# Where the index weights are turned, the index dots are spaced and the latent root is spread in a sparse-attention selection stage

## The diff under test

The index weights are turned in job `a_idx` 1 (after its 17th matmul) instead of job `a_idx` 0 (after the 29th), into bank 6 instead of 3, and the turn waits for the second rotation of `a_keys` instead of the emptied `a_keys` banks. ScalarE scales them there later, and TensorE waits for that ahead of the first dot instead of ahead of `a_idx` 1. Six dots instead of five lie in each of `a_idx` 2 and 3, and the last six lie earlier. The latent root is spread to bank 5 inside `a_q` 0 instead of to bank 0 inside `a_qmem`; the latent norm moves from step (1, 4) to (2, 0) of VectorE's search. ScalarE copies the last queries ahead of the `a_uv` weight split, and loads its Exp table ahead of the `a_q` 1 split.

```diff
-        ROPES_AT = {(2, 8): (0, 2), (3, 2): (2, 4), (3, 9): (4, 6), (3, 13): (6, 8)}
+        ROPES_AT = {(2, 9): (0, 2), (3, 3): (2, 4), (3, 10): (4, 6), (3, 14): (6, 8)}
-        DOTS_AT = {("a_idx", 2): [(i, k, k + 1) for k, i in enumerate((10, 18, 27, 38, 46))],
-                   ("a_idx", 3): [(i, k + 5, k + 6) for k, i in enumerate((10, 18, 27, 38, 46))],
-                   ("a_kv", 0): [(8, 10, 11), (17, 11, 12), (30, 12, 14), (38, 14, 16), (46, 16, 18)],
-                   ("a_qmem", 0): [(6, 18, 20), (14, 20, 22), (22, 22, 24)]}
-        LATE_DOTS = 12
+        DOTS_AT = {("a_idx", 2): [(i, k, k + 1) for k, i in enumerate((9, 16, 24, 32, 40, 47))],
+                   ("a_idx", 3): [(i, k + 6, k + 7) for k, i in enumerate((9, 16, 24, 32, 40, 47))],
+                   ("a_kv", 0): [(8, 12, 13), (17, 13, 14), (30, 14, 16), (38, 16, 18), (46, 18, 20)],
+                   ("a_qmem", 0): [(4, 20, 22), (12, 22, 24)]}
+        LATE_DOTS = 14
 ...
             def turn_w_idx():
-                pe.wait_ge(*emptied("a_keys", 0))
+                pe.wait_ge(S["rope_ready"], 2)
 ...
-                    last = nc.tensor.transpose(banks[3][:, ...
+                    last = nc.tensor.transpose(banks[6][:, ...
 ...
             def kv_spread():
                 pe.wait_ge(S["rows_inverse"], HEADS + 4)
-                spread_rows(banks[0], square[:, 0, :], P).then_inc(S["rows_spread"], 1)
+                pe.wait_ge(S["relu_used"], 2 * len(DOTS))
+                spread_rows(banks[5], square[:, 0, :], P).then_inc(S["rows_spread"], 1)
 ...
                     pe.wait_ge(S["rope_ready"], 10 if k >= LATE_DOTS else 2 + t + 1)
+                    if k == 0:
+                        pe.wait_ge(S["w_idx_ready"], 1)
 ...
-            woven_job("a_idx", 0, {28: turn_w_idx})
-            pe.wait_ge(S["w_idx_ready"], 1)
-            woven_job("a_idx", 1, {})
+            woven_job("a_idx", 0, {})
+            woven_job("a_idx", 1, {16: turn_w_idx})
 ...
-                                    18: latent, 34: kv_spread})
-            pe.wait_ge(S["norm_ready"], TILES_BEFORE["kv"] + 2)
-            for j in range(4):
+                                    22: latent})
+            pe.wait_ge(S["root_ready"], NORM_NO["kv"] + 1)
+            woven_job("a_q", 0, {10: kv_spread})
+            for j in range(1, 4):
                 split_job(start_split("a_q", j), DT, 2 * P, h_parts, None)
 # ScalarE
-            act.wait_ge(S["w_idx_turned"], 1)
-            nc.scalar.activation(small[:, 0:TB * IDX_HEADS], banks[3][:, 0:TB * IDX_HEADS], ACT.Copy, ...)
 ...
-                if j:
-                    first, end = ((0, 10), (10, 20), (20, 36))[j - 1]
+                if j == 0:
+                    act.wait_ge(S["w_idx_turned"], 1)
+                    nc.scalar.activation(small[:, 0:TB * IDX_HEADS], banks[6][:, 0:TB * IDX_HEADS], ACT.Copy, ...)
+                else:
+                    first, end = ((0, 12), (12, 24), (24, 40))[j - 1]
 ...
+            nc.scalar.activation(small[:, 122:123], con("eps", 1), ACT.Sqrt)
+            relu(40, 44)
             split_job(slot_after(FIRST["a_kv"]))
-            nc.scalar.activation(small[:, 122:123], con("eps", 1), ACT.Sqrt)
-            relu(36, 40)
 ...
-            relu(40, 2 * len(DOTS))
+            relu(44, 2 * len(DOTS))
 ...
+            nc.scalar.activation(small[:, 124:125], con("zero", 1), ACT.Exp)
             split_job(slot_after(FIRST["a_qmem"]))
-            wait_norm(act, "kv")
-            for c in range(2):
-                nc.scalar.activation(kv_split[0][:, c, :], kv_low[:, c, :], ACT.Copy).then_inc(S["half_upper"], 1)
             for j in range(4):
-                split_job(slot_after(FIRST["a_q"] + j))
+                if j < 3:
+                    split_job(slot_after(FIRST["a_q"] + j))
 ...
                 partner_halves(rot_q(j), q_tiles[:, 2 * j:2 * j + 2, :], S[("rot_ready", "x_then_odd_rot_in")[j % 2]])
-            nc.scalar.activation(small[:, 124:125], con("zero", 1), ACT.Exp)
+                if j == 0:
+                    wait_norm(act, "kv")
+                    for c in range(2):
+                        nc.scalar.activation(kv_split[0][:, c, :], kv_low[:, c, :], ACT.Copy).then_inc(S["half_upper"], 1)
+            split_job(slot_after(FIRST["a_q"] + 3))
 # VectorE: weighted() in groups that follow the dots; the latent norm reads bank 5
-                    if (b, k) == (1, 4):
+                    if (b, k) == (2, 0):
                         latent_norm()
-                    if (b, k) == (1, 7):
+                    if (b, k) == (1, 10):
                         memory_queries()
 # GpSimd
-            lower_job("a_q", 1, 4)
-            for c in range(2):
-                ...   # lower part of the latent
+            lower_job("a_q", 1)
 ...
             lower_job("a_q", 2)
+            for c in range(2):
+                ...   # lower part of the latent
```

More of the change, by code:

```diff
@@ L1400, in turn_w_idx @@
             def turn_w_idx():
-                pe.wait_ge(*emptied("a_keys", 0))
+                pe.wait_ge(S["rope_ready"], 2)
                 for b in range(TB):
-                    last = nc.tensor.transpose(banks[3][:, b * IDX_HEADS:(b + 1) * IDX_HEADS], tile(8)[32:48, b * P:(b + 1) * P],
+                    last = nc.tensor.transpose(banks[6][:, b * IDX_HEADS:(b + 1) * IDX_HEADS], tile(8)[32:48, b * P:(b + 1) * P],
                                                cons[32:48, CON["ident"] + 32:CON["ident"] + 48])
@@ L2048, in _ @@
             partner_halves(rot_sin[:, 0, :], rot_cos[:, 0, :], S["rot_ready"])
-            act.wait_ge(S["w_idx_turned"], 1)
-            nc.scalar.activation(small[:, 0:TB * IDX_HEADS], banks[3][:, 0:TB * IDX_HEADS], ACT.Copy,
-                                 scale=(IDX_HEADS * 64) ** -0.5).then_inc(S["w_idx_ready"], 1)
             def relu(first, end):
@@ L2068, in _ @@
                 partner_rows(rot_sin, rot_cos)
-                if j:
-                    first, end = ((0, 10), (10, 20), (20, 36))[j - 1]
+                if j == 0:
+                    act.wait_ge(S["w_idx_turned"], 1)
+                    nc.scalar.activation(small[:, 0:TB * IDX_HEADS], banks[6][:, 0:TB * IDX_HEADS], ACT.Copy,
+                                         scale=(IDX_HEADS * 64) ** -0.5).then_inc(S["w_idx_ready"], 1)
+                else:
+                    first, end = ((0, 12), (12, 24), (24, 40))[j - 1]
                     relu(first, first + 2)
@@ L2631, in _ @@
             turned_tiles(1)
-            weighted(4, 10)
+            weighted(4, 12)
             scaled = index_tiles(2)
-            weighted(10, 14)
+            weighted(12, 16)
             dve.wait_ge(*scaled)
             turned_tiles(2)
-            weighted(14, 20)
+            weighted(16, 24)
             scaled = index_tiles(3)
-            weighted(20, 22)
+            weighted(24, 26)
             dve.wait_ge(*scaled)
             turned_tiles(3)
-            weighted(22, 36)
+            weighted(26, 40)
             scaled_job("a_kv", 0, [(kv_low[:, m, :], m, P) for m in range(2)])
-            weighted(36, 48)
+            weighted(40, 48)
             dve.wait_ge(S["root_ready"], NORM_NO["kv"] + 1)
@@ L2651, in latent_norm @@
                 for c in range(2):
-                    nc.vector.scalar_tensor_tensor(out=kv_low[:, c, :], in0=kv_low[:, c, :], scalar=col("kv_g", c), in1=banks[0][:],
+                    nc.vector.scalar_tensor_tensor(out=kv_low[:, c, :], in0=kv_low[:, c, :], scalar=col("kv_g", c), in1=banks[5][:],
                                                    op0=ALU.mult, op1=ALU.mult).then_inc(S["norm_ready"], 1)
@@ L2953, in _ @@
                 nc.gpsimd.tensor_tensor(diagonal, diagonal, con("after_fill"), ALU.add).then_inc(S["pool_tiles"], 1)
-            lower_job("a_q", 1, 4)
-            for c in range(2):
-                pool.wait_ge(S["half_upper"], KV_HALVES + c + 1)
-                nc.gpsimd.tensor_tensor(kv_split[1][:, c, :], kv_low[:, c, :], kv_split[0][:, c, :].bitcast(F32), ALU.subtract).then_inc(S["half_lower"], 1)
+            lower_job("a_q", 1)
             def scaled_queries(pair):
@@ L2973, in _ @@
             lower_job("a_q", 2)
+            for c in range(2):
+                pool.wait_ge(S["half_upper"], KV_HALVES + c + 1)
+                nc.gpsimd.tensor_tensor(kv_split[1][:, c, :], kv_low[:, c, :], kv_split[0][:, c, :].bitcast(F32), ALU.subtract).then_inc(S["half_lower"], 1)
             p, use = one("a_uk", 0)
```

## The program it belongs to

```python
q, c_kv, k_rope, q_idx, k_idx, w_idx, q_mem = split_cols(h @ w_in, A_SPLITS)   # 1024, 256, 32, 16*64, 64, 16, 256
q = apply_partial_rope(q.reshape(B, S, 8, 128), cos32, sin32)
k_rope = apply_partial_rope(k_rope[:, :, None, :], cos32, sin32)[:, :, 0]
c_kv = rmsnorm(c_kv, kv_norm)
q_idx = apply_partial_rope(q_idx.reshape(B, S, 16, 64), cos16, sin16)
k_idx = apply_partial_rope(k_idx[:, :, None, :], cos16, sin16)[:, :, 0]
w_idx = w_idx * (16 * 64) ** -0.5
dots = einsum('bqhd,bsd->bqhs', q_idx, k_idx)
score = einsum('bqhs,bqh->bqs', relu(dots), w_idx)          # causal, then the top 128 of each query
_, idx = lax.top_k(score, 128)
# attention over the chosen keys: keys from w_uk and k_rope, values from w_uv, both of c_kv
```

## Where the time went without the edit

| | before |
|---|---|
| time, median of 3 (lowest to highest) | 2098.21 us (2096.07 to 2098.29) |
| profiled execution: time, span | 2093.14 us, 2091.3 us |
| TensorE, VectorE, ScalarE, GpSimd busy in the span | 98%, 47%, 42%, 40% |
| granted TensorE clock | 0.999 |
| stretch 905.85 to 1000 us: TensorE, VectorE busy | 89.24, 70.58 of 94.15 us |
| stretch 1000 to 1040 us: TensorE, VectorE busy | 39.55, 37.96 of 40 us |
| stretch 1040 to 1062 us: TensorE, VectorE busy | 18.97, 21.14 of 22 us |

### Profiler output for the unedited kernel

One profiled execution on the slowest core, in us unless ns is written; L12 is line 12 of the kernel. 1 busy time (PEld: TensorE's weight loads), 2 busy tenths in 40 slices (PEclk: granted clock), 3 DMA queues, 4 the chain that ended last, 5 costly groups with the idle time before them and its releaser, 6 DMA issues.

```text
span 2091.3 us, 28597 instructions
## 1 busy us (share of the span) xinstructions
PE 2058.3 (98%) x10618; PEld 1735.0 (83%) x10618; DVE 989.1 (47%) x1909; ACT 885.9 (42%) x1307; POOL 840.8 (40%) x273
## 2 busy tenths in 40 slices
PE   9999999999999999999999999999999999999998
PEld 6888877788888888876878888888887688888887
DVE  4889688573411011376985344034323934431432
ACT  3355445363443122534366453233423954432332
POOL 3443432444344444443713443444443044444443
PEclk9999999999999999999999999999999999999999
DMA  9654311235233342332202433333432034324322
GB/s 370 244 183 127 102 61 61 90 98 181 67 103 92 101 118 79 97 108 66 79 24 64 113 100 89 112 102 97 143 86 74 2 96 120 101 79 122 101 73 88
DMA packets 304071, 220.15 MB, mean 105 GB/s; under 512 B 13584, under 2 KB 288144, under 8 KB 301680
## 3 DMA queue, kind: packets, MB, share of 16 engines
q1 hardware_dynamic: 293216, 195.67, 31.4%
q10 hardware_dynamic: 10768, 23.33, 3.7%
HBM read 213.48 MB, written 2.10 MB: 103 GB/s over the span
## 4 chain that ended last, share of the span: by engine, by line
PE 82%; DVE 10%; issue 4%; ACT 3%; POOL 2%; ACTq 0%; DVEq 0%; POOLq 0%
PE bank L912 68%; PE bank L1135 2%; PE bank L1347 2%; DVE bank L2287 2%; PE bank L1325 2%; DVE arena L2784 1%; PE bank L1283 1%; DVE small L2782 1%; DVE bank L2250 1%; PE bank L1334 1%; PE bank L1430 1%; PE bank L1183 1%; DVE bank L2229 1%; POOL w_split_out L2824 1%; ACT w_split L1585 1%
## 5 line engine op out<-in xcount | busy, mean ns | idle before, releaser
L912 PE MATMUL bank<-h_hi,w_split 128*128 128x512 f32 x3696 | 1118.2, 381 | 1.8 <-DVE arena L2652 1.1
L2824 POOL TENSOR_TENSOR w_split<-wslots,w_split 128x2048 fp32r<-128x2048 f32 (+3 forms) x174 | 712.8, 4097 | 987.6 <-ACT w_split L1585 549.5
L912 PEld LDWEIGHTS bank<-h_hi,w_split 128*128 128x128 f32 x3696 | 697.9, 189 | 116.5 <-issue 15.7
L912 PE MATMUL bank<-h_lo,w_split 128*128 128x512 f32 x1848 | 701.1, 379 | 0.0
L912 PEld LDWEIGHTS bank<-h_lo,w_split 128*128 128x128 f32 x1848 | 349.3, 189 | 51.1 <-issue 3.4
L912 PE MATMUL bank<-hid_hi,w_split 128*128 128x512 f32 x1056 | 315.9, 379 | 1.9 <-DVE hid_lo L2532 1.9
L1606 ACT ACTIVATE w_split<-wslots 128x2048 fp32r<-128x2048 f32 (+2 forms) x80 | 141.4, 1767 | 368.0 <-PE bank L912 368.0
L1585 ACT ACTIVATE w_split<-wslots 128x2048 fp32r<-128x2048 f32 (+3 forms) x91 | 158.7, 1744 | 298.6 <-PE bank L912 277.0
L912 PEld LDWEIGHTS bank<-hid_hi,w_split 128*128 128x128 f32 x1056 | 199.6, 189 | 31.4 <-DVE hid_lo L2532 3.2
L912 PE MATMUL bank<-hid_lo,w_split 128*128 128x512 f32 x528 | 200.1, 379 | 0.0
L2250 DVE SCALAR_TENSOR_TENSOR bank<-arena,cols,bank 128x512 f32<-128x512 f32 x240 | 161.4, 750 | 5.5 <-ACT bank L1699 4.9
(11 more groups left out here) (341 smaller groups left out, 2353.5 us busy)
## 6 DMA issues: line engine op xcount, KB each, us to landing
wslots<-in_f_w_up SPq DMA_DIRECT2D x88, 512.0 KB, 4.7
wslots<-in_w_in SPq DMA_DIRECT2D x24, 1024.0 KB, 5.4
wslots<-in_w_ffn_up SPq DMA_DIRECT2D x44, 512.0 KB, 4.6
arena<-in_w_ada ACTq DMA_DIRECT2D x8, 2048.0 KB, 9.6
wslots<-in_f_w_down SPq DMA_DIRECT2D x16, 768.0 KB, 4.9
wslots<-in_a_w_in SPq DMA_DIRECT2D x10, 1024.0 KB, 5.3
wslots<-in_f_w_down SPq DMA_DIRECT2D x16, 640.0 KB, 4.6
arena<-in_w_ada_first SPq DMA_DIRECT2D x8, 1024.0 KB, 18.7
```

Source lines behind the costliest of these rows:

```text
L912: return nc.tensor.matmul(bank[:], w, woven(x), start=start, stop=stop)
L2824: last = nc.gpsimd.tensor_tensor(part[:, 1, cols_of], slot(p, 1, size)[:, 0, cols_of], part[:, 0, cols_of].bitcast(F32), ALU.subtract)
```

## On the chip

Run time stayed within half a per cent, up by 0.25%.

| | before | changed |
|---|---|---|
| median of 11 (lowest to highest) | 2096.62 us (2094.87 to 2100.39) | 2102.09 us (2099.88 to 2104.89) |
| ratio, 95% interval | 1 | 1.0025, 1.0017 to 1.0032 |
| profiled execution: time, span | 2093.14, 2091.3 us | 2104.89, 2103.1 us |
| first matmul of the key job in the profile | 887.25 us | 889.40 us |
| from there: first index dot | 37.55 us | 38.87 us |

The kernel became 5.5 us slower. Start times of two profiles are compared from the first matmul of the key job, since the two executions had already drifted 2.15 us apart by then. The 6.5 us between the first logits are the cost inside the stage in these two executions.

A forecast was written before the change was run, and what follows sets the result against it. The prediction took VectorE's search of the largest index scores to end the stage, with TensorE setting the pace afterwards. The search was to end 2 to 3.5 us earlier: 2098.2 - 3.2 = 2095.0 us, likely 2090.0 to 2099.0.

The forecast's parts named there:

- 2.4 us earlier: Start of VectorE's search: 4.2 us gained within the memory-query job minus 1.8 us for that job's later start.
- VectorE's search ends the stage: End of the stage: VectorE searches without a pause until the first attention logits, for which TensorE waits 2.25 us.
- the turn costs about 2.5 us of waiting, and index job 1 ends 1.5 us later: Index job 1: TensorE waits about 2.5 us at the turn for the rotary key's rotation; the job ends 1.5 us later.
- The step that failed: Ahead of the memory-query job: two more dots add about 2 us, 1.7 us come back, the job begins 1.8 us later.
- from that job's start the search comes after 11.0 us instead of 15.2: Memory-query job: two dots fewer and dots ten matmuls earlier bring the search's start from 15.2 to about 11.0 us.
- the mask operation and GpSimd's weight subtraction meet again: VectorE's search: the subtraction moves about 3.4 us earlier and meets the mask operation again; if they miss, 3.5 us more won.
- the latent norm only changes its place in VectorE's order: VectorE's search: the latent norm moves within the order of operations and changes nothing else; no size given.
- The way to slower that the prediction named: ScalarE holds the last weight split until the second query rotation; TensorE ends the stage, about 2100.5 us; slower had chance 0.07.

## Afterwards

### Why the prediction was wrong

It forecast 2095.0 us, 2090 to 2099, which was 3.2 us faster than the 2098.21 us known of the kernel before (the text had 3 us as the likeliest gain, the sum took 3.2). The measured time was 2102.09 us, 5.5 us slower than the kernel before, which took 2096.62 us beside it.

**The main cause.** Attention starts when two paths have met: VectorE's search of the largest scores, and TensorE's key and value products. The change delayed both. Its closer index dots and its later turn (transposition) of the index weights started the search 3.05 us later, where 2.4 us earlier had been forecast. And its new order on ScalarE hung the key copies on a rotation inside that search: TensorE stood 5.07 us in the key product, then ran at half clock, and finished 2.8 us after the search. With the dots alone put back the kernel took 2097.59 us (ratio to before 1.0007, against 1.0025); with the key copies freed from the rotation, 2099.92 us; with the turn put back, 2099.88 us; with dots and key copies undone, 2096.56 us; with all three undone, 2094.91 us (0.9991, 0.9980 to 1.0002). Putting the dots back won the most, 4.5 us; in the profiles 2.1 us of that are a mask operation of the search (4.37 us in the changed kernel, 2.24 with the dots back), which then met less of a GpSimd subtraction.

**That VectorE's search ends the stage** was right for the kernel before, where TensorE waited 2.25 us for the first logits. It was carried over to the changed kernel, where VectorE waited 2.80 us for TensorE.

**That the turn costs about 2.5 us of waiting, and index job 1 ends 1.5 us later,** was right. The wait was 2.27 us and the first dot, one matmul earlier in its job, came 1.32 us later. Not foreseen: in three of the four profiled executions that had this wait of 2.27 or 2.28 us, the clock fell behind it and the first dot came 3.0 to 3.2 us late. With the turn in its old place the wait was 1.57 or 1.58 us and the first dot stood at 37.3 to 37.6 us in all four profiles.

**The step that failed:** two more dots were to cost about 2 us, cheaper dots and vanished waits to give back 1.7, so that the memory-query job would begin 1.8 us later. It began 7.3 us later. (Its first dot came at 975.84 us behind seven matmuls before, and at 984.86 us behind five after; at 0.216 us each it began 87.1 and 94.4 us into the stage.) The price of about 2 us matches what two dots take on TensorE (1.13 us for one of the widest where nothing waits). In truth each waits for two PSUM banks that the dot before it filled and that ScalarE and VectorE must empty first. At five dots in a job a dot cost 1.14 us, at six 1.50 us, with TensorE idle up to 0.63 us ahead of one; the two index jobs paid 6.2 us for two dots more. (Both added dots are of the widest form, so a small part of the dearer mean is their width.) The latent's job behind them, with eight dots as before, gave back 0.4 us, not 1.7: with 1.5 us for the turn that makes the 7.3 us.

**That from that job's start the search comes after 11.0 us instead of 15.2** was right: 11.1 instead of 15.35 us. The net was 4.25 gained against 7.3 lost, where 1.8 had been forecast as lost.

**That the mask operation and GpSimd's weight subtraction meet again** was right, but the subtraction, forecast 3.4 us earlier, came 2.4 us later in the stage. The operation took 4.37 us and ended at 1016.82 us, 0.15 us after the subtraction; before it was 3.89 us and 0.16 us. With the dots back it took 2.24 us and ended 0.15 us after the subtraction. The other two mask operations took 0.36 to 0.62 us in every profile. The Trainium skill, "SBUF — State Buffer", section "SBUF: two separate sides", tells of a port pair that GpSimd shares with some VectorE operations, which the one that starts first keeps for its whole instruction while the other waits; these ends agree with it.

**That the latent norm only changes its place in VectorE's order** overlooked what follows it. The norm (1.40 us) moved out of the first block into the second, which changes nothing for the next rotation, but the rotations also moved one step later (1.52 us). With the late search and the longer mask operations, the second rotation came 5.3 us later, and ScalarE may not go on without it.

**The way to slower that the prediction named**, ScalarE holding the value split and the key copies until that rotation, at about 2100.5 us, was real. Put into the kernel before, with the search starting where it did, it alone cost 2.4 us (ratio 1.0017, 1.0006 to 1.0029). The prediction gave slower a chance of 0.07 and no reason for so little. In the changed kernel the rotation began 154.9 us into the stage and the held part of the key product 7.1 us behind it, at 162.0 us; in the kernel before that part began at 156.2 us. With the search 3 us earlier than before, as forecast, and the rotation 1.5 us later in it, the same 7.1 us give about 155 us (an estimate, which no run tested), and the hold would have cost nothing against the kernel before. So the late search also made this way as dear as it was.

The timings of the single edits are less sharp than the traces: the intervals with the key copies freed and with the turn put back overlap that of the changed kernel. How the 5.5 us divide among the parts is read from the traces and stays good to about 1 us, as the parts overlap and the clock falls in some executions and not in others.

### What to carry to other kernels

Price a small operation woven between others by the whole loop that frees its buffers, not by its own time: find the closest pair in the trace and see whether anything already waits there. When a stage ends where two engines' paths meet, follow both through the change, and ask of every operation put in front of another on a third engine what it may have to wait for. An engine that takes its work in program order passes one late input on to all the work behind it: here ScalarE stood 5.4 us.

### What the runs showed of the hardware

A short wait could cost more than itself. After TensorE's waits of 2.27 to 2.28 us in the middle of a job, the granted clock stayed at 1.00 (2.4 GHz) in one execution and fell to 0.50 (1.2 GHz) in three others (0.61 to 0.69 on the mean over the stretches of 2 to 3 us behind the wait), about 1.7 us lost each. After its waits of 5.0 to 5.4 us in the key product it was at 0.50 in all four executions that had one, and with the key copies freed it fell to 0.50 behind waits of 3.10 to 3.14 us for the value weights in all three. After the waits of 1.57 and 1.58 us it stayed at 1.00 in all four, and no dot came late. The Trainium skill, "TensorE: Matmul & The Clock Gate", section "What's actually happening", says that "the default state is throttled, and activity releases the throttle"; the two levels here agree with it.
